# Inverse of the delta rule's triangular matrix: diagonal blocks of 8 by substitution, doubling from 8

## The edit

Level 0 now makes diagonal blocks of 8 instead of 2, and doubling starts there: four levels (b = 8, 16, 32, 64). The masks `levels` shrink accordingly, and three tables are new, one of them (`row_from`, 96x672) loaded by a DMA of its own into `sq`. For each head GpSimd masks `a_tr` to its diagonal blocks of 8, and TensorE packs them (`compact`, three products with 8 columns) into 96x24. ScalarE copies the 96x192 of all heads. TensorE brings row k of every block to all rows of the block (seven products), after which 30 filler products run on TensorE. VectorE does seven steps of substitution, each a multiplication and a dependent subtraction for all heads at once, then spreads the packed inverses over the eight `d_in`. The first turn goes from `d_in` to `d_tr`.

```diff
-LEVELS = 7
+LEVELS = 5
+BASE = 8
...
+            def compact(h):
+                pe.wait_ge(dn["pair"], h + 1)
+                if h == 0:
+                    pe.wait_ge(dn["gate"], DNH)
+                for c in range(NC):
+                    n = (h * NC + c) * BASE
+                    mm = nc.tensor.matmul(bank[3][0:C, n:n + BASE], x_st[:, h % 4, c * C:(c + 1) * C], tb("own_place"),
+                                          start=True, stop=True)
+                mm.then_inc(dn["block"], 1)
...
                 prepare(h)
+                if h:
+                    compact(h - 1)
             pe.wait_ge(dn["kt_out"], NC * DNH)
+
+            pe.wait_ge(dn["at"], DNH)
+            pe.wait_ge(dn["qk"], DNH)
+            compact(DNH - 1)
+            pe.wait_ge(dn["low"], 1)
+            pe.wait_ge(dn["from"], 16)
+            for k in range(BASE - 1, 0, -1):
+                nc.tensor.matmul(bank[ROW_BANK[k - 1]][0:C, 0:DNH * NC * k], row_from[:, (k - 1) * C:k * C],
+                                 by_block(low)[:, :, 0:k], start=True, stop=True).then_inc(dn["rows8"], 1)
+            keep_clock(30, 3)
...
+            act.wait_ge(dn["block"], DNH)
+            nc.scalar.activation(low, bank[3][0:C, 0:NB], ACT.Copy).then_inc(dn["low"], 1)
...
             dve.wait_ge(dn["kt_out"], NC * DNH)
+            dve.wait_ge(dn["unit"], 1)
+            inv3, part3 = by_block(inv_b), by_block(part_b)
+            for k in range(BASE - 1, 0, -1):
+                dve.wait_ge(dn["rows8"], BASE - k)
+                row = bank[ROW_BANK[k - 1]][0:C, 0:DNH * NC * k].rearrange("p (n t) -> p n t", t=k)
+                st(nc.vector.tensor_tensor(part3[:, :, 0:k], inv3[:, :, k:k + 1].to_broadcast([C, DNH * NC, k]), row, ALU.mult))
+                st.settle()
+                st(nc.vector.tensor_tensor(inv3[:, :, 0:k], inv3[:, :, 0:k], part3[:, :, 0:k], ALU.subtract))
+                st.settle()
             for n in range(DNH):
-                dve.wait_ge(dn["pair"], n + 1)
-                nc.vector.tensor_tensor(by_chunk(d_tr[:, n, :]), tb("ident_c").unsqueeze(1).to_broadcast([C, NC, C]),
-                                        by_chunk(x_st[:, n % 4, :]), ALU.subtract).then_inc(dn["d"], 1)
+                full = d_in[:, n, :].rearrange("p (c b t) -> p c b t", c=NC, t=BASE)
+                own = inv3[:, n * NC:(n + 1) * NC, :].unsqueeze(2).to_broadcast([C, NC, C // BASE, BASE])
+                blocks_of = tb("own_block").unsqueeze(1).unsqueeze(3).to_broadcast([C, NC, C // BASE, BASE])
+                nc.vector.tensor_tensor(full, own, blocks_of, ALU.mult).then_inc(dn["d"], 1)
```

More of the change, by code:

```diff
@@ L85, in tables @@
     lev = [((j // (2 * b) == i // (2 * b)) & (i % (2 * b) < b) & (j % (2 * b) >= b)) * 1.0
-           for b in (1 << n for n in range(1, LEVELS))]
+           for b in (BASE << n for n in range(LEVELS - 1))]
     t["levels"] = np.concatenate(lev, 1)
-    t["pairs"] = ((i == j + 1) & (j % 2 == 0)) * 1.0
+    t["own_block"] = (j // BASE == np.arange(C // BASE)[None, :]) * 1.0
+    t["own_place"] = (j % BASE == np.arange(BASE)[None, :]) * 1.0
     t["ident_c"] = np.eye(C)
@@ L97, in tables @@
     sin = np.concatenate([-sin[0:16], sin[16:32]], 0)
+    late = np.concatenate([(j == i // BASE * BASE + k) * 1.0 for k in range(1, BASE)], 1)
     t["mla_q"] = np.concatenate([np.concatenate([plain, cos, sin], 0), np.concatenate([cos, sin, plain], 0)], 1)
+    t["row_from"] = late
     return t
@@ L317, in build @@
         o_gate = m
+        NB = DNH * NC * BASE
+        row_from = sq[0:C].rearrange("p s t -> p (s t)")[:, 0:(BASE - 1) * C]
+        low, inv_b, part_b = q_raw[0:C, 0:NB], k_raw[0:C, 0:NB], th[0:C, 0:NB]
         neg_a = sb("neg_a", [1], 64)
@@ L324, in build @@
             "pair", "clear", "x", "x_out", "dd", "d", "t", "d_in", "ks", "r", "u", "u_out", "o", "o_out", "s_up", "s_new",
-            "osq", "osum", "oroot", "ohi", "olo", "oinv", "onorm", "ospread", "zero", "pads", "bgt_out", "eg", "ot")}
+            "osq", "osum", "oroot", "ohi", "olo", "oinv", "onorm", "ospread", "zero", "pads", "bgt_out", "eg", "ot", "block", "low", "rows8", "unit", "from")}
         block = ctx.enter_context(nc.Block())
@@ L383, in _ @@
                 if name == "w_dn_out":
+                    sp.wait_ge(sq_used, 5 * KT)
+                    sp.dma_start(row_from, table[0:C, kept + 2 * SEQ:]).then_inc(dn["from"], 16)
                     sp.wait_ge(dn["ssq"], 2 * DNH)
                     sp.dma_start(q_sq[:, 0:SEQ], table[:, kept:kept + SEQ]).then_inc(mla_in, 16)
-                    sp.dma_start(k_sq[:, 0:SEQ], table[:, kept + SEQ:]).then_inc(mla_in, 16)
+                    sp.dma_start(k_sq[:, 0:SEQ], table[:, kept + SEQ:kept + 2 * SEQ]).then_inc(mla_in, 16)
                 if n > 1:
@@ L450, in pre_norm_act, with keep_clock @@
             x_split_act(act, m, cols, KT * int(name[3]), (xt_ready, KT * int(name[3])))
-        def keep_clock(count):
+        def keep_clock(count, at=6):
             for _ in range(count):
-                nc.tensor.matmul(bank[6][:, 0:2 * P], ones_r, fixed_r[:, 0:2 * P], start=True, stop=True)
+                nc.tensor.matmul(bank[at][:, 0:2 * P], ones_r, fixed_r[:, 0:2 * P], start=True, stop=True)
         def sums_pe(pe, name, tiles, cols, where=7):
@@ L1338, in build @@
         GAP_HEADS = 4
+        ROW_BANK = (2, 7, 6, 1, 0, 5, 4)
         def dn_bank(d, which):
@@ L1456, in turn @@
                     cc = slice(c * C, (c + 1) * C)
-                    mm = nc.tensor.transpose(bank[4 + n % 2][0:C, cc], d_tr[:, n % DNH, cc], ident[0:C, 0:C])
+                    src = d_in if n < DNH else d_tr
+                    mm = nc.tensor.transpose(bank[4 + n % 2][0:C, cc], src[:, n % DNH, cc], ident[0:C, 0:C])
                 mm.then_inc(dn["t"], 1)
@@ L1632, in dn_act @@
                 key_copies(h)
+            act.wait_ge(dn["block"], DNH)
+            nc.scalar.activation(low, bank[3][0:C, 0:NB], ACT.Copy).then_inc(dn["low"], 1)
             for n in range((LEVELS - 1) * DNH):
                 act.wait_ge(dn["t"], n + 1)
-                src, dst = by_chunk(bank[4 + n % 2][0:C, 0:TP]), by_chunk(d_in[:, n % DNH, :])
+                src, dst = by_chunk(bank[4 + n % 2][0:C, 0:TP]), by_chunk((d_in if n >= DNH else d_tr)[:, n % DNH, :])
                 if n >= DNH:
@@ L1834, in dn_dve, with by_block @@
             out_dve(dve, "w_dn_out")
+        def by_block(ap):
+            return ap.rearrange("p (n t) -> p n t", t=BASE)
         def by_chunk(ap):
@@ L1842, in half_of @@
         def half_of(ap, lv, which):
-            b = 1 << lv
+            b = BASE << (lv - 1)
             if C % (2 * b):
@@ L1856, in dn_pool @@
             nc.gpsimd.memset(q_st[:, :, 0:PAD], 0.0).then_inc(dn["pads"], 1)
+            nc.gpsimd.tensor_copy(by_block(inv_b), tb("own_place").unsqueeze(1).to_broadcast([C, DNH * NC, BASE])).then_inc(dn["unit"], 1)
             for n in range(DNH):
@@ L1859, in dn_pool @@
                 if n >= 4:
-                    pool.wait_ge(dn["d"], n - 3)
-                nc.gpsimd.tensor_tensor(by_chunk(x_st[:, n % 4, :]), by_chunk(a_tr[:, n, :]),
-                                        tb("pairs").unsqueeze(1).to_broadcast([C, NC, C]), ALU.mult).then_inc(dn["pair"], 1)
+                    pool.wait_ge(dn["block"], n - 3)
+                split = "p (c b t) -> p c b t"
+                blocks_of = tb("own_block").unsqueeze(1).unsqueeze(3).to_broadcast([C, NC, C // BASE, BASE])
+                nc.gpsimd.tensor_tensor(x_st[:, n % 4, :].rearrange(split, c=NC, t=BASE), a_tr[:, n, :].rearrange(split, c=NC, t=BASE),
+                                        blocks_of, ALU.mult).then_inc(dn["pair"], 1)
             for lv in range(1, LEVELS):
-                pool.wait_ge(dn["d"], DNH)
+                pool.wait_ge(dn["block"], DNH)
                 if lv >= 3:
```

## The program it belongs to

```python
kk = jnp.einsum('bhnid,bhnjd->bhnij', kc, kc)
A = jnp.where(strict, kk * dec * bc[..., :, None], 0.0)
lhs = A + jnp.eye(C, dtype=jnp.float32)
rhs = jnp.concatenate([kc * (bc * jnp.exp(gc))[..., None], vc * bc[..., None]], axis=-1)
sol = lax.linalg.triangular_solve(lhs, rhs, left_side=True, lower=True, unit_diagonal=True)
```

## Baseline

| quantity | before |
|---|---|
| median of three runs | 1283.09 us |
| the profiled execution's own time | 1281.6 us |
| span of the profile | 1279.6 us |
| TensorE matmul busy | 1217.2 us (95%) |
| VectorE busy | 880.7 us (69%) |
| ScalarE busy | 713.3 us (56%) |
| GpSimd busy | 60.9 us (5%) |
| mean granted TensorE clock | 0.98 |
| chain that ended last: TensorE / VectorE / ScalarE | 85% / 8% / 5% |
| first to last product of line 1441 (start times) | 592.7 to 652.8 us |

### Its profile

The page is one execution under the profiler, slowest core; times in us unless marked ns, Lnnn a source line. Parts: engine busy times, 40 slices in busy tenths (PEclk is TensorE's granted clock), DMA queues, the critical chain, the costliest instruction groups (busy, mean ns, idle before and its releaser), DMA issues.

```text
span 1279.6 us, 26519 instructions
## 1 busy us (share of the span) xinstructions
PE 1217.2 (95%) x9553; PEld 1138.7 (89%) x9553; DVE 880.7 (69%) x1691; ACT 713.3 (56%) x1478; POOL 60.9 (5%) x69
## 2 busy tenths in 40 slices
PE   5999999999999899988998999999988999999996
PEld 5888878999999799977996899999988999899995
DVE  4888866777744677865444587785466886778874
ACT  6777665665644468563234456664545655555543
POOL 0000000111200000011000011220000000000000
PEclk9999999999999999988997999999998999999999
DMA  6442323455565254520000436556624443444431
GB/s 244 130 130 99 130 64 119 133 179 176 152 179 144 84 189 148 168 83 2 2 2 1 132 101 190 178 168 184 196 90 131 126 149 117 132 139 141 131 116 34
DMA packets 49972, 160.27 MB, mean 125 GB/s; under 512 B 5488, under 2 KB 8432, under 8 KB 49776
## 3 DMA queue, kind: packets, MB, share of 16 engines
q1 hardware_dynamic: 49904, 159.35, 40.2%
HBM read 158.28 MB, written 1.05 MB: 125 GB/s over the span
## 4 chain that ended last, share of the span: by engine, by line
PE 85%; DVE 8%; ACT 5%; issue 2%; DMA 0%; ACTq 0%; SPq 0%; DVEq 0%
PE bank L360 22%; PE bank L362 21%; PE bank L361 21%; PE bank L418 3%; PE bank L1441 2%; PE bank L1449 2%; PE bank L868 2%; ACT w_hi L341 2%; DVE rstd L435 1%; DVE w_lo L346 1%; PE bank L848 1%; PE bank L833 1%; PE bank L1457 1%; DVE t_sin L1097 1%; PE bank L830 1%
## 5 line engine op out<-in xcount | busy, mean ns | idle before, releaser
L346 DVE TENSOR_TENSOR w_lo<-raw,w_hi 128x1024 fp32r<-128x1024 f32 (+5 forms) x332 | 370.3, 1121 | 199.1 <-ACT w_hi L341 198.2
L360 PE MATMUL bank<-x_hi,w_hi 128*128 128x272 f32 (+2 forms) x1624 | 476.5, 293 | 14.3 <-DVE x_lo L467 10.1
L362 PE MATMUL bank<-x_hi,w_lo 128*128 128x272 f32 (+2 forms) x1624 | 463.8, 286 | 0.0
L361 PE MATMUL bank<-x_lo,w_hi 128*128 128x272 f32 (+2 forms) x1624 | 463.3, 285 | 0.0
L341 ACT ACTIVATE w_hi<-raw 128x1024 fp32r<-128x1024 f32 (+5 forms) x332 | 314.4, 955 | 96.1 <-PE bank L362 88.3
L360 PEld LDWEIGHTS bank<-x_hi,w_hi 128*128 128x128 f32 x1624 | 306.1, 188 | 32.3 <-issue 20.7
L361 PEld LDWEIGHTS bank<-x_lo,w_hi 128*128 128x128 f32 x1624 | 306.9, 189 | 0.2
L362 PEld LDWEIGHTS bank<-x_hi,w_lo 128*128 128x128 f32 x1624 | 306.6, 189 | 0.0
L360 PE MATMUL bank<-hid_hi,w_hi 128*128 128x272 f32 (+1 forms) x352 | 102.4, 291 | 0.0
L362 PE MATMUL bank<-hid_hi,w_lo 128*128 128x272 f32 (+1 forms) x352 | 100.4, 285 | 0.0
L361 PE MATMUL bank<-hid_lo,w_hi 128*128 128x272 f32 (+1 forms) x352 | 99.9, 284 | 0.0
(11 more groups left out here) (286 smaller groups left out, 1890.4 us busy)
## 6 DMA issues: line engine op xcount, KB each, us to landing
raw<-w_up SPq DMA_DIRECT2D x88, 512.0 KB, 3.9
raw<-w_attn SPq DMA_DIRECT2D x32, 512.0 KB, 4.6
raw<-w_dn SPq DMA_DIRECT2D x32, 512.0 KB, 4.1
raw<-w_moba SPq DMA_DIRECT2D x32, 512.0 KB, 3.9
raw<-w_down SPq DMA_DIRECT2D x32, 384.0 KB, 3.2
raw<-w_down SPq DMA_DIRECT2D x32, 320.0 KB, 3.3
raw<-w_mla SPq DMA_DIRECT2D x16, 384.0 KB, 3.2
raw<-w_attn_out SPq DMA_DIRECT2D x8, 512.0 KB, 4.3
```

The source lines that it names most:

```text
L346: nc.vector.tensor_tensor(w_lo[:, q, 0:wd], raw[:, q, 0:wd], w_hi[:, q, 0:wd].bitcast(F32), ALU.subtract).then_inc(lo_done, 1)
L360: nc.tensor.matmul(dst, hi, src[0][:, k, c0:c1], start=first, stop=False)
L361: nc.tensor.matmul(dst, hi, src[1][:, k, c0:c1], start=False, stop=False)
L362: return nc.tensor.matmul(dst, lo, src[0][:, k, c0:c1], start=False, stop=last)
```

## Forecast, written ahead of the run

The prediction took TensorE to bound the kernel where the change acts, in doubling. Its terms, -20.3 + 3.4 + 2 - 1 = -15.9 us, gave a forecast of 1267 us, with a range of 1263 to 1273.

## Timing with the edit

The edit saved 1.4% of the run time.

The changed kernel takes 1265.82 us, median of four runs (1264.64 to 1266.77), against 1283.3 us before (four runs, 1281.4 to 1284.64): a ratio of 0.9864 with a 95% interval of 0.9847 to 0.9882, so 15.1 to 19.6 us faster, 17.5 by the medians. The profiled executions, 1281.6 and 1266.77 us with spans of 1279.6 and 1264.8 us, are 14.8 us apart.

What follows compares the result with a forecast made beforehand.

Steps and rivals of the forecast that it cites:

- The levels: In doubling: two levels of eight heads removed, 16 x 1.27 = 20.3 us saved, all on the path.
- The serial chain ahead of doubling: From VectorE's first subtraction to the first product of doubling: some 9.5 us instead of 6.1, +3.4 us.
- Its first part: Ahead of substitution: last mask, packing, ScalarE's copy and first row product, about 1.5 us beyond VectorE's old start.
- The 14 substitution instructions: On VectorE ahead of doubling: 14 dependent instructions at 0.3 us each, 4.2 us.
- the last part: Just ahead of doubling: eight spreads of 96x288 with their turns, about 0.45 us each, 3.7 us.
- Packing in the preparation: In the preparation: six short products per head on TensorE, without slack until the last heads, 0.3 us a head, +2 us.
- The clock: At the start of doubling: 30 fillers beside the substitution save part of some 2.5 us lost to lower clock, -1 us.
- the way to a slower kernel: In doubling: TensorE stays at 1.2 GHz through four levels, adding some 34 us, near 1301 us; slower by over 0.3%: 0.02.

## Afterwards

### Why the prediction was right, and where its terms were off

**Main cause.** The kernel is faster because two levels of doubling are gone. Before, TensorE had no pause in doubling (busy 49.00 of the 49 us from 599 to 648), each head of a level took 1.27 us there, and no other work ran meanwhile, so 16 head steps are 20.3 us. The kernel before with only these two levels left out, and nothing in their place, took 1263.43 us instead of 1283.08, and the stretch from the last projection to the recurrence shrank by 20.5 us (102.57 to 82.08). That kernel leaves part of each inverse out. The change forms the whole inverse with other work, which costs 7.3 us more, and wins 2.1 back through the clock: the stretch is 87.45 us, 15.1 less than before. The prediction said 15.9 less in all and 1267 us; measured were 1265.82 us, 17.5 less by the medians and 14.8 by the spans of the two profiles.

**The levels.** Predicted were 20.3 us, all on the path; with the two levels left out alone, doubling shrank by 20.4 us (62.00 to 41.63). With blocks of 4, which put one level back into the changed kernel, doubling took 10.26 us more, for 8 x 1.27 = 10.2. This step was right.

**The serial chain ahead of doubling.** From the end of the preparation to the first product of doubling the prediction put +3.4 us; measured were +5.14 (6.89 to 12.03 us), so this term was under-sized by 1.7 us. (Its three parts add up to 9.4 us, not to the 9.5 that the sum used.) Its first part (last mask, packing, copy, first row product) was put at 1.5 us beyond the old start of VectorE and took 1.7. The 14 substitution instructions were put at 4.2 us and took 4.07. The miss is the last part, eight spreads on VectorE, each with its turn (TensorE transposes `d_in`, ScalarE copies it to `d_tr`), put at 3.7 us; it took 602.13 - 596.66 = 5.47. The prediction let the turns start with the first spread, but the 30 filler products stand ahead of them in TensorE's list and ran at 1.2 GHz for more than half of their time, 5.26 us in all, so the first turn waited until 598.55, some 1.5 us longer than its operand made it. Leaving the fillers out does not mend this part: it then took 602.86 - 597.53 = 5.33 us, with the turns started 1.4 us sooner but paced at 1.2 GHz (4.82 us for the eight, against 3.58). The 3.7 us wanted both an early start and the full clock, and no kernel here had both.

The length of the VectorE instructions depends mostly on a fixed part: 0.19 us at 24 columns, 0.33 at 168, so 0.14 us for 144 more columns. The Trainium skill, "VectorE: DVE Perf Modes", section "The TRN2 errata — SBUF-src ops pay a fixed extra latency per instruction", gives (N + 151) / 0.96 ns for a float32 tensor_tensor of N elements, which it states for 512 and 2048. By that an estimate for 24 and 168 columns is 182 and 332 ns, and the trace agrees with 0.19 and 0.33 us. Because so much of an instruction is fixed, a step done for all 24 matrices at once costs little more than for a few, which keeps the chain at 4 us.

**Packing in the preparation.** Predicted +2 us, measured +2.05 between the second and the last head (16.19 to 18.24 us), and +2.2 for the preparation as a whole. The prediction spread it as 0.3 us a head and gave TensorE no slack until the last heads. In fact the packing of a head holds TensorE for 0.5 us (the three products of a head count as six in the profile; doing them twice lengthened each head but the last by just that), and the time from one head to the next grew by 0.54 us at first (2.25 to 2.79), by 0.22 to 0.32 later (2.93 to 3.25 for most) and by 0.12 ahead of the last head (2.92 to 3.04). At the last head part of it fell into a pause, as TensorE's wait for ScalarE's copies shrank there from 1.05 to 0.62 us. So the total was right, but not its split. The products are not cheap for their few columns: with 4 columns instead of 8 six of them show the same 0.60 us, and their spacing, 0.5 / 6 = 0.083 us, is that of products with 96 columns in doubling (15 in the 1.27 us of a head, 0.085 us each). The Trainium skill, "TensorE: Matmul & The Clock Gate", section "LDWEIGHTS (loading the stationary operand)", puts the load of the stationary operand at its columns / 1.2 ns, in which the moving operand does not enter: an estimate of 80 ns for these 96 columns. The trace agrees with a spacing of 83 to 85 ns.

**The clock.** The prediction gave the fillers -1 us; measured were -2.1 in doubling (41.68 us without them, 39.55 with them), and perhaps -0.6 more behind it. Before, TensorE was busy 1.44 of the 3 us from 588 to 591, then the granted clock fell to 0.50, 1.2 GHz, and doubling started slow (windows of the kernel before: length, PE, PEld, DVE, ACT, POOL, clock, DMA share, GB/s):

```profile
588.00:591.00 3.00, 1.44 (x10) 0.85 (x11) 3.00 (x5) 1.56 (x5) 2.55 (x3) 0.98 0.02 5
591.00:594.00 3.00, 2.89 (x18) 2.60 (x19) 0.62 (x3) 1.22 (x3) 1.09 (x2) 0.50 0.00 0
```

After, the clock falls as well (0.50 from 593.4 to 596), but over the fillers, and is back at 1.00 when doubling starts. Without the fillers, and nothing else changed, it stayed at 0.50 from 596 to 607, the kernel took 1268.59 us, and the stretch grew by 1.96 us. The Trainium skill, "TensorE: Matmul & The Clock Gate", section "What's actually happening", says that "the default state is throttled, and activity releases the throttle"; the trace agrees, since the clock came back in both kernels while TensorE was kept busy, once by fillers (from 596.7 us on) and once by doubling itself (from 607.8). That also answers the way to a slower kernel that the prediction named, at 1.2 GHz through all four levels, near 1301 us: the clock comes back in the levels without any filler, and doubling then took only 2.1 us more.

**What made it come out.** In part it is luck. The chain was under-sized by 1.7 us and the return of the clock by 1.1 in doubling, with 0.6 more behind it, and these two misses cancel. Nothing in the prediction made them equal. In the measured stretches the terms sum to -20.4 + 5.1 + 2.2 - 2.1 = -15.2 us (-15.12 before rounding), and with the 0.6 us behind them to -15.7, where -15.9 was predicted. The medians are 17.5 us apart, 1.8 more than that, with an interval of 15.1 to 19.6 that holds both; where the rest lies is open, as the two profiled executions are only 14.8 us apart.

### What to carry to other kernels

A doubling scheme pays a whole level for its smallest blocks, where a product of 96x96 does the work of a few columns: here 10.2 us a level, against some 0.6 us for one step of substitution on VectorE for all matrices at once (0.85 us with its row product and fillers, by blocks of 4 against 8). Price such an exchange by the serial chain it needs (engine changes, dependent instructions at their fixed cost, distribution back to all operands) and not by its arithmetic. If the bounding engine idles meanwhile, ask what its clock will be when it starts again: here fillers that hold up the next real work by 1.5 us were still worth 2 us in the stretch (87.45 against 89.41 us).

### What the runs showed of the hardware that was not expected

Removing the fillers, which stood in front of the turns, hardly brought the turns to an end sooner: they started 1.4 us earlier after the spread, and yet the first product of doubling came only 0.14 us sooner, because eight turns with their copies took 4.82 us at 1.2 GHz and 3.58 at 2.4.

A stretch that no kernel changed, the recurrence and norm, took 40.53, 40.48 and 40.47 us in the three kernels without fillers (before, two levels left out, fillers removed) and 39.93 us in each of the three with them (the changed kernel, blocks of 4, packing twice). The windows of its end show it (before, then after; columns as above, the first window begins 30 us after the recurrence does):

```profile
684.71:687.71 3.00, 0.72 (x2) 0.60 (x3) 1.84 (x1) 0.35 (x1) 0.00 (x0) 0.79 0.00 0
```

```profile
671.68:674.68 3.00, 0.79 (x3) 0.66 (x4) 1.87 (x2) 0.29 (x1) 0.00 (x0) 1.00 0.00 0
674.68:677.68 3.00, 2.87 (x7) 1.66 (x6) 2.45 (x7) 0.71 (x2) 0.00 (x0) 0.59 0.00 0
```

TensorE is equally idle in the first window, but the clock falls within it before and only behind it after. The other four traces divide in the same way: the clock in this window is 0.75 in the two other kernels without fillers and 1.00 in the two others with them. So a change in one stage can go with half a microsecond more or less in a later one, through the moment at which the clock falls. Why that moment goes with the fillers, some 75 us earlier, was not tested.
